# Up blocks of a decoder layer's MLP: one 512-column matmul over the high and low part of x in four of seven products

## The chip, the core and the metric

The kernel runs on one core of one Trainium2 chip. The metric is the device time of one execution in microseconds. Engines are named as in the profile: PE is TensorE's matmul side and PEld its weight-load side, DVE is VectorE, ACT is ScalarE, POOL is GpSimd and SP is SyncE, which issues most DMAs. L883 is line 883 of the kernel's source.

## What is computed

A decoder layer over 512 tokens of width 2048 in float32: differential attention and an mLSTM branch in parallel, a gated merge, a cross-attention, and an MLP. The change touches only the first half of the MLP:

```python
hf = rms_norm(x, norm_mlp[l])
x = x + jnp.square(jax.nn.relu(hf @ w_up[l])) @ w_down[l]   # w_up 2048 x 8192, w_down 8192 x 2048
return rms_norm(x, norm_final)
```

## The kernel before

**Precision.** Each float32 operand of a matmul is split into a high part of type float32r and a low part, the rest. A product is then three matmuls: high by high, high by low, low by high (w_hi x_hi, w_hi x_lo, w_lo x_hi), summed in PSUM. ACT writes a weight's high part (`unit_split_hi`, L883, tile `fhi`), DVE its low part (`unit_split_lo`, L1406, tile `flo`).

**Up stage.** Sixteen up blocks each make 512 of the 8192 hidden features for all 512 tokens. A block is a Strassen product of 2 x 2 quarters: seven products, in PE's order P1, P2, P6, P7, P5, P4, P3. Each product is two units (u = 0, 1), so that a block has 14 units, n = 0 to 13. A unit has two halves (m) of four steps (i) of three matmuls: 24 matmuls, each with a 128x128 weight tile as the stationary operand and 256 columns of x as the moving one. So a block has 336 matmuls. DVE also makes the weight sums of the Strassen scheme (`weight_sum`, L1427).

**Rings and order.** `fhi` and `flo` have four buffers: ACT's split of unit n waits until PE has used unit n-4 (`unit_used`), DVE's waits for ACT's, and PE's unit n waits for DVE's (`unit_lo`). Weights come by SP, four loads of 1 MB a block, each issued when DVE has split unit 9, 10, 11 or 12 of the block before (`load_next`).

**Reads of PSUM.** P1, P6 and P5 add up in one bank, P3 follows in it; P7 and P4 share another, P2 has its own (`up_bank`). ACT copies the running sums after P1, P6 and P7 to SBUF (`product_read`, L1279, ahead of its units 5, 9 and 11). DVE adds such a copy to a bank after P2, P5 and P4 (`hidden`, L2017, ahead of its units 7, 13 and 1 of the next block), giving the quarters C11, C22 and C21 of the hidden features. The fourth, C12, is read by ACT with its Relu straight from P3's bank (`feature`, L1291, at n = 3 of the next block). ACT squares all four. The features are then summed (`feature_sum`, L2029), split (`operand_hi`, L1304, and `operand_lo`, L2035) and stored to DRAM by a DMA on ACT's queue.

**Down stage.** Sixteen down blocks take them back (`side_P`) as the stationary operand, with 512 columns of w_down as the moving one (L2615 to L2619). DVE adds each product to the output (`land`, L2091), and from the third product of a block on PE waits for the landing before the last (`pair_free`). Operands of the last up block are made during the first down block.

Of the kernel before, what the change touches and what calls it, by code (L numbers as in the profile page):

```python
# [34 lines left out]
KD = D // P  # L35
# [11 lines left out]
BLK = 512  # L47
# [12 lines left out]
B_ABR, B_MBR, B_OUT, B_CQ, B_CO, B_FF = 18, 22, 26, 30, 31, 35  # L60
# [13 lines left out]
UP_FRESH = ("P1", "P2", "P7")  # L74
UNITS = 14
RING = 4
N_UP = 16
# [7 lines left out]
STAGES = 3  # L85

# [72 lines left out]
def operands_until(b, by):  # L159

    return 8 + b.of(7, 1 - 7 * by + 7 if isinstance(b.turn, int) and b.of(1) == N_UP - 1 and by == 1 else 7 - 7 * by)


def stage(b, name):
# [38 lines left out]
def hybrid_layer(nc, x, mem, norm_mix, w_in, b_igate, b_fgate, conv_w, conv_b, lam_q1, lam_k1, lam_q2, lam_k2,  # L203
# [11 lines left out]
    def const(name, shape, dt=F32):  # L215
# [51 lines left out]
    A = RAW + 64 * KB  # L267
# [32 lines left out]
    S = R2 + 32 * KB + 256  # L300
# [37 lines left out]
    t1_hi, t1_lo = (at(f"t1_{n}", S + (2 + 8 * i) * KB, [P, 8, 256], F32R) for i, n in enumerate(("hi", "lo")))  # L338
    t2_hi, t2_lo = (at(f"t2_{n}", R + 8 * i * KB, [P, 8, 256], F32R) for i, n in enumerate(("hi", "lo")))
    t3_hi, t3_lo = (at(f"t3_{n}", A + (16 + 8 * i) * KB, [P, 8, 256], F32R) for i, n in enumerate(("hi", "lo")))  # L340
    t1_f, t3_f = at("t1_f", S + 10 * KB, [P, 8, 256]), at("t3_f", A + 24 * KB, [P, 8, 256])
    x_operand = {"P1": (b11_hi, b11_lo), "P2": (x_low[:, 0, 0], x_low[:, 0, 1]), "P3": (x_low[:, 1, 0], x_low[:, 1, 1]),
                 "P7": (t3_hi, t3_lo), "P6": (t2_hi, t2_lo), "P5": (t1_hi, t1_lo), "P4": (x_top_r[:, :, 0], x_top_r[:, :, 1])}

    staged = [at(f"staged{i}", R2 + 4 * i * KB, [P, 2, BLK], F32R) for i in range(STAGES)]
# [20 lines left out]
    assert 3648 + MH * (MV + 1) * 4 <= 9 * KB  # L366


    acc = [nc.alloc_psum_tensor(f"acc{m}", [P, BLK], F32) for m in range(4)]
    aux = [nc.alloc_psum_tensor(f"aux{m}", [P, BLK], F32) for m in range(4)]  # L370


    gates_dram = nc.dram_tensor("gates_scratch", [9, P, 4 * SEQ], F32).ap()
# [71 lines left out]
    def freed(blk, m, turn=0):  # L445

        return turn + (uses_before(blk, m) + 1)
# [14 lines left out]
    def up_bank(b, name):  # L462

        if name in ("P7", "P4"):
            return acc[3]
        return acc[2] if name == "P2" else acc[b.first % 2]

    def ring(b, n):

# [81 lines left out]
    def cols(k, n=P):  # L551
        return slice(k * n, (k + 1) * n)
# [310 lines left out]
    def _(act):  # L863
# [405 lines left out]

        def product_read(b, name):  # L1270

            k = ("P1", "P6", "P7").index(name)
            act.wait_ge(unit_used, b.units(2 * PRODUCTS.index(name) + 2))
            if isinstance(b.turn, int) and b.of(1) == 0:
                if k == 0:
                    act.wait_ge(x2_stored, 64)
            else:
                act.wait_ge(dve_read, b.of(3, (1, 3, 2)[k] - 3))
            nc.scalar.activation((xc1, xc2, xv1)[k][:], up_bank(b, name)[:], ACT.Copy).then_inc(act_read, 1)  # L1279
# [33 lines left out]
        def operands_at(b, n):  # L1313

            for name in operand_list(b):
                if OPERAND_POS[name] == n - 1:
                    store_operand(b, name)
            if n == 0:
                feature(b, 1)
            if n == 3:  # L1320
                feature(b, 2)
                feature(b, 3)
            for name in operand_list(b):
                if OPERAND_POS[name] == n:
                    operand_hi(b, name)
# [69 lines left out]
    def _(dve):  # L1395
# [612 lines left out]
        def hidden(b, name):  # L2008

            k = ("C11", "C22", "C21").index(name)  # L2010
            done, bank, add, c = (("P2", up_bank(b, "P2"), xc1, c11[b.first % 2]), ("P5", up_bank(b, "P5"), xv1, c22),
                                  ("P4", up_bank(b, "P4"), xc2, c21))[k]
            dve.wait_ge(unit_used, b.units(2 * PRODUCTS.index(done) + 2))
            dve.wait_ge(act_read, b.of(3, (1, 3, 2)[k]))
# [151 lines left out]
    def _(pe):  # L2166
# [391 lines left out]
        def up_unit(b, n, hooks=None):  # L2558

            first = isinstance(b.turn, int) and b.of(1) == 0  # L2560
            name, u = PRODUCTS[n // 2], n % 2
            pe.wait_ge(unit_lo, b.units(n + 1))
            if u == 0:
                if name == "P1":
                    if first:
                        pe.wait_ge(bank_free[0], freed(B_CO + 3, 0))
                    elif not isinstance(b.turn, int) or b.of(1) > 1:
                        pe.wait_ge(hid_ready, b.of(8, -16 + 7))
                elif name == "P2" and not first:
                    pe.wait_ge(dve_read, b.of(3, -3 + 1))  # L2570
                elif name == "P7" and not first:
                    pe.wait_ge(dve_read, b.of(3, -3 + 3))
                elif name in ("P6", "P5", "P4"):
                    pe.wait_ge(act_read, b.of(3, ("P6", "P5", "P4").index(name) + 1))
                elif name == "P3":
                    pe.wait_ge(dve_read, b.of(3, 2))
            if first:
                pe.wait_ge(x_part, x_parts(f"{name} lo" + (" " + "ab"[u] if name in ("P1", "P2", "P3") else "")))
            x_hi, x_lo = x_operand[name]
            w_hi, w_lo = (f[ring(b, n)][:].rearrange("p (k n) -> p k n", k=4) for f in (fhi, flo))  # L2580
            for m in range(2):
                bank = up_bank(b, name)[:, 256 * m:256 * (m + 1)]
# [12 lines left out]
        def down_unit(b, n):  # L2595
# [4 lines left out]
            if u == 0:  # L2600
                if d % 2 == 0 and name in ("P1", "P5"):
                    h, loads = (0, 4) if name == "P1" else (1, 3)
                    pe.wait_ge(side_loaded[i_][h], b.turn * (b.per * 4 * loads) + (SUM_LOADS[i_][h] * 16 + (d // 4 + 1) * 16 * loads))
                p = PRODUCTS.index(name)
                if isinstance(b.turn, int) and b.of(1) == N_UP + 1 and p < 2:
                    pe.wait_ge(dve_read, 3 * N_UP)
                    pe.wait_ge(hid_ready, 8 * N_UP - 1)
                if p >= 2:
                    pe.wait_ge(pair_free, b.pairs(p - 1))
            a_hi, a_lo = sides[i_][name][:, 0], sides[i_][name][:, 1]  # L2610
# [88 lines left out]
```

## Time and profile before

| | |
|---|---|
| median of 3 runs | 2786.38 us (2786.22 to 2786.72) |
| the profiled execution | 2785.64 us |
| its span in the profile | 2783.8 us |
| PE busy | 2741.3 us, 98% |
| DVE busy | 1902.1 us, 68% |
| ACT busy | 1193.4 us, 43% |
| chain that ended last | PE 95%, DVE 2%, DMA 1%, ACT 1% |

The page's strip of busy tenths cuts the span in 40 slices of 69.6 us. The up stage runs from 1491 us to 2151 us, slices 22 to 31, and in its steady slices PE stands at 9, DVE at 8, ACT at 5 or 6. The duration that the profile gives to a matmul holds its way through the array, and neighbours overlap. What a matmul costs in a dense stream is therefore read from the distance between starts, not from its duration.

### The profile page before, as it was taken

What the parts mean: (1) busy time and instruction counts of PE and PEld (TensorE: products, weight loads), DVE (VectorE), ACT (ScalarE), POOL (GpSimd) and SP (SyncE); (2) the same over time, 40 slices, a digit from 0 to 9 for tenths busy, and PEclk for the clock granted to TensorE, in tenths of its full rate; (3) what the DMA queues carried; (4) which work ended last, traced back from release to release, by engine and by line L of the source; (5) the groups of instructions that cost most, each with busy time, mean ns of one, the idle gap of its engine ahead of it and who ended that gap; (6) DMA issues with size and microseconds to landing.
All of it is one profiled execution on the core that took longest, in us unless ns stands there. A gap on an engine that the chain in (4) does not pass through costs nothing.

```text
span 2783.8 us, 39187 instructions
## 1 busy us (share of the span) xinstructions
PE 2741.3 (98%) x14985; PEld 2374.6 (85%) x14985; DVE 1902.1 (68%) x2381; ACT 1193.4 (43%) x1587; POOL 55.1 (2%) x134
## 2 busy tenths in 40 slices
PE   8999999999999999999998999999999999999998
PEld 7888888888788888888877999999999788888887
DVE  6674354554567556532347888888887999999994
ACT  6342243343433223322346566665655433333333
POOL 1000000000000000000000000000000000000000
PEclk9999999999999999999999999999999999999999
DMA  7544223233342223542222555456558955556532
GB/s 274 186 177 152 91 90 119 92 105 136 135 168 91 91 99 101 188 173 92 89 64 94 192 205 204 168 206 212 180 181 318 375 199 196 212 211 226 198 137 104
DMA packets 172568, 454.42 MB, mean 163 GB/s; under 512 B 10697, under 2 KB 10810, under 8 KB 160314
## 3 DMA queue, kind: packets, MB, share of 16 engines
q1 hardware_dynamic: 138808, 375.49, 38.5%
q10 hardware_dynamic: 33666, 77.66, 7.2%
q8 instruction: 61, 1.00, 0.1%
q14 instruction: 33, 0.27, 0.0%
HBM read 367.13 MB, written 85.98 MB: 163 GB/s over the span
## 4 chain that ended last, share of the span: by engine, by line
PE 95%; DVE 2%; DMA 1%; ACT 1%; issue 0%; POOL 0%; ACTq 0%; POOLq 0%; DVEq 0%
PE acc L2193 14%; PE acc L2195 14%; PE acc L2194 14%; PE acc L2585 7%; PE acc L2588 7%; PE acc L2587 7%; PE aux L2615 3%; PE aux L2619 3%; PE aux L2617 3%; PE acc L2615 3%; PE acc L2617 3%; PE acc L2619 3%; PE acc L2301 1%; PE aux L2301 1%; PE acc L2303 1%; PE acc L2305 1%
## 5 line engine op out<-in xcount | busy, mean ns | idle before, releaser
L883 ACT ACTIVATE fhi<-flat 128x1024 fp32r<-128x1024 f32 x388 | 410.0, 1059 | 498.6 <-PE acc L2588 151.1
L1406 DVE TENSOR_TENSOR flo<-flat,fhi 128x1024 fp32r<-128x1024 f32 x388 | 472.2, 1220 | 117.7 <-ACT fhi L883 116.7
L1401 DVE TENSOR_TENSOR wlo<-raw,whi 128x2048 fp32r<-128x2048 f32 x112 | 256.6, 2291 | 317.9 <-ACT whi L871 316.9
L2193 PE MATMUL acc<-act_hi,whi 128*128 128x512 f32 x1088 | 432.7, 398 | 2.1 <-DVE vaug L1533 1.4
L2195 PE MATMUL acc<-act_hi,wlo 128*128 128x512 f32 x1088 | 425.0, 391 | 0.0
L2194 PE MATMUL acc<-act_lo,whi 128*128 128x512 f32 x1088 | 424.1, 390 | 0.0
L871 ACT ACTIVATE whi<-raw 128x2048 fp32r<-128x2048 f32 x112 | 213.8, 1909 | 307.6 <-PE acc L2195 287.0
L2193 PEld LDWEIGHTS acc<-act_hi,whi 128*128 128x128 f32 x1088 | 204.4, 188 | 45.9 <-issue 2.8
L2195 PEld LDWEIGHTS acc<-act_hi,wlo 128*128 128x128 f32 x1088 | 204.2, 188 | 43.9
L2194 PEld LDWEIGHTS acc<-act_lo,whi 128*128 128x128 f32 x1088 | 204.6, 188 | 39.5
L2585 PE MATMUL acc<-t_hi,fhi 128*128 128x256 f32 x768 | 218.3, 284 | 3.7 <-DVE flo L1406 3.7
L2587 PE MATMUL acc<-t_lo,fhi 128*128 128x256 f32 x768 | 217.9, 284 | 0.0
L2588 PE MATMUL acc<-t_hi,flo 128*128 128x256 f32 x768 | 217.9, 284 | 0.0
L2615 PE MATMUL aux<-fhi,side_P 128*128 128x512 f32 x448 | 175.4, 391 | 4.8 <-DVE x_half L2091 4.8
L2617 PE MATMUL aux<-flo,side_P 128*128 128x512 f32 x448 | 174.9, 390 | 0.0
L2619 PE MATMUL aux<-fhi,side_P 128*128 128x512 f32 x448 | 174.9, 390 | 0.0
L2615 PE MATMUL acc<-fhi,side_P 128*128 128x512 f32 x392 | 152.6, 389 | 0.0
L2617 PE MATMUL acc<-flo,side_P 128*128 128x512 f32 x392 | 152.5, 389 | 0.0
L2619 PE MATMUL acc<-fhi,side_P 128*128 128x512 f32 x392 | 152.5, 389 | 0.0
L2585 PEld LDWEIGHTS acc<-t_hi,fhi 128*128 128x128 f32 x768 | 148.1, 193 | 4.2 <-DVE flo L1406 4.2
L2585 PE MATMUL acc<-x_low,fhi 128*128 128x256 f32 x512 | 145.8, 285 | 5.3 <-DVE x_low L1967 4.0
L2587 PEld LDWEIGHTS acc<-t_lo,fhi 128*128 128x128 f32 x768 | 148.1, 193 | 0.0
(402 smaller groups left out, 5887.0 us busy)
## 6 DMA issues: line engine op xcount, KB each, us to landing
raw<-in_w_in SPq DMA_DIRECT2D x64, 1024.0 KB, 5.1
flat<-in_w_up SPq DMA_DIRECT2D x64, 1024.0 KB, 8.2
flat<-in_w_down SPq DMA_DIRECT2D x64, 1024.0 KB, 5.1
hid_scratch<-staged ACTq DMA_DIRECT2D x114, 512.0 KB, 6.4
side_P<-hid_scratch SPq DMA_DIRECT2D x56, 1024.0 KB, 8.0
flat<-in_w_in SPq DMA_DIRECT2D x16, 1024.0 KB, 5.8
raw<-in_w_out SPq DMA_DIRECT2D x16, 1024.0 KB, 5.1
sum_place<-sums_scratch SPq DMA_DIRECT2D x13, 1024.0 KB, 7.3
```

The costliest lines, as they stand in the source:

```text
L883: nc.scalar.activation(tiles(fhi[ring(b, n)][:], down), unit_source(b, down, n), ACT.Copy).then_inc(unit_hi, 1)
L1401: nc.vector.tensor_tensor(wlo[n % 2][:], raw[n % 4][:], whi[n % 2][:].bitcast(F32), ALU.subtract).then_inc(lo_ready, 1)
L1406: nc.vector.tensor_tensor(tiles(flo[ring(b, n)][:], down), unit_source(b, down, n), tiles(fhi[ring(b, n)][:], down).bitcast(F32), ALU.subt ...
L2193: nc.tensor.matmul(dst, s_hi, v_hi, start=first, stop=False)
L2194: nc.tensor.matmul(dst, s_hi, v_lo, start=False, stop=False)
L2195: ins = nc.tensor.matmul(dst, s_lo, v_hi, start=False, stop=last)
L2585: nc.tensor.matmul(bank, w_hi[:, i, cols(m)], x_hi[:, k, :], start=name in UP_FRESH and n % 2 == 0 and m == 0 and i == 0, stop=False, skip ...
L2587: nc.tensor.matmul(bank, w_hi[:, i, cols(m)], x_lo[:, k, :], start=False, stop=False, skip_group_check=True)
L2588: ins = nc.tensor.matmul(bank, w_lo[:, i, cols(m)], x_hi[:, k, :], start=False, stop=u == 1 and i == 3, skip_group_check=True)
L2615: nc.tensor.matmul(bank[:], a_hi[:, k, cols(m)], w_hi[:, i, :], start=k == 0 and name in FRESH, stop=False, skip_group_check=True)
L2617: nc.tensor.matmul(bank[:], a_hi[:, k, cols(m)], w_lo[:, i, :], start=False, stop=False, skip_group_check=True)
L2619: ins = nc.tensor.matmul(bank[:], a_lo[:, k, cols(m)], w_hi[:, i, :], start=False, stop=k == 3, skip_group_check=True)
```

## The change

In P2, P3, P4 and P5 the two matmuls with the weight's high part (w_hi x_hi and w_hi x_lo, 256 columns each) become one of 512 columns: its moving operand is x's high and low part, two stretches of 256 columns, and its output a whole PSUM bank, the low part's columns in the second half. P1, P6 and P7 keep three matmuls. Each product now takes two banks, one for each half m. The second halves are added at the reads: after P2, P5 and P4 DVE adds first the sum half and the copy, then the low half (one more instruction, which waits for the first). For C12 ACT now copies P3's sum half to SBUF at n = 3, DVE adds the low half at n = 4 (`last_hidden`), and ACT takes Relu and square at n = 5. The tiles `t1` and `t3` are laid side by side for it, and `up_bank` uses the `aux` banks as well.

```diff
+MERGED = ("P2", "P3", "P4", "P5")
+READS = ("C11 h", "C11", "C22 h", "C22", "C21 h", "C21", "C12")
...
+    acc_pair = [nc.alloc_psum_tensor(f"acc{m}", [P, 2, BLK], F32) for m in range(2)]
+    aux_pair = [nc.alloc_psum_tensor(f"aux{m}", [P, 2, BLK], F32) for m in range(2)]
...
         if name in ("P7", "P4"):
-            return acc[3]
-        return acc[2] if name == "P2" else acc[b.first % 2]
+            return aux_pair[0]
+        return aux_pair[1] if name == "P2" else acc_pair[b.first % 2]
...
-            k = ("P1", "P6", "P7").index(name)
+            k = ("P1", "P6", "P7", "P3").index(name)
...
-            if k < 3:
-                act.wait_ge(dve_read, b.of(3, k + 1))
-                nc.scalar.activation(c[:], c[:], ACT.Relu).then_inc(hid_ready, 1)
-            else:
-                act.wait_ge(unit_used, b.units(UNITS))
-                if not isinstance(b.turn, int) or b.of(1):
-                    act.wait_ge(side_lo, b.of(7, 8))
-                nc.scalar.activation(c[:], up_bank(b, "P3")[:], ACT.Relu).then_inc(hid_ready, 1)
+            act.wait_ge(dve_read, reads(b, ("C11", "C22", "C21", "C12")[k]))
+            nc.scalar.activation(c[:], c[:], ACT.Relu).then_inc(hid_ready, 1)
...
             if n == 3:
                 feature(b, 2)
+                product_read(b, "P3")
+            if n == 5:
                 feature(b, 3)
...
-            nc.vector.tensor_tensor(c[:], bank[:], add[:], ALU.add).then_inc(dve_read, 1)
+            nc.vector.tensor_tensor(in_halves(c), up_result(b, done), in_halves(add), ALU.add).then_inc(dve_read, 1)
+            dve.wait_ge(dve_read, reads(b, name + " h"))
+            nc.vector.tensor_tensor(in_halves(c), up_low(b, done), in_halves(c), ALU.add).then_inc(dve_read, 1)
+
+        def last_hidden(b):
+
+            dve.wait_ge(act_read, b.of(4, 4))
+            nc.vector.tensor_tensor(in_halves(c12), up_low(b, "P3"), in_halves(c12), ALU.add).then_inc(dve_read, 1)
...
             if n == 1:
                 hidden(b, "C21")
+            if n == 4:
+                last_hidden(b)
...
-                    nc.tensor.matmul(bank, w_hi[:, i, cols(m)], x_hi[:, k, :], start=name in UP_FRESH and n % 2 == 0 and m == 0 and i == 0,
-                                     stop=False, skip_group_check=True)
-                    nc.tensor.matmul(bank, w_hi[:, i, cols(m)], x_lo[:, k, :], start=False, stop=False, skip_group_check=True)
+                    fresh = name in UP_FRESH and u == 0 and i == 0
+                    if name in MERGED:
+                        nc.tensor.matmul(both, w_hi[:, i, cols(m)], x_both[name](k), start=fresh, stop=False, skip_group_check=True)
+                    else:
+                        nc.tensor.matmul(bank, w_hi[:, i, cols(m)], x_hi[:, k, :], start=fresh, stop=False, skip_group_check=True)
+                        nc.tensor.matmul(bank, w_hi[:, i, cols(m)], x_lo[:, k, :], start=False, stop=False, skip_group_check=True)
                     ins = nc.tensor.matmul(bank, w_lo[:, i, cols(m)], x_hi[:, k, :], start=False, stop=u == 1 and i == 3,
                                            skip_group_check=True)
```

## Rows read from the trace of the kernel before

**Rows 1.** The page: busy time of each engine, and its chain by engine.
```profile
PE 2741.3 (98%) x14985; PEld 2374.6 (85%) x14985; DVE 1902.1 (68%) x2381; ACT 1193.4 (43%) x1587; POOL 55.1 (2%) x134
...
PE 95%; DVE 2%; DMA 1%; ACT 1%; issue 0%; POOL 0%; ACTq 0%; POOLq 0%; DVEq 0%
```
**Rows 2.** Stretches (from:to, us): busy us and instructions of each engine, clock, DMA.
```profile
1490.00:1530.00 40.00, 30.97 (x228) 30.04 (x227) 37.40 (x30) 28.15 (x37) 0.00 (x0) 0.91 0.09 30
...
1600.00:1700.00 100.00, 100.00 (x836) 100.00 (x835) 84.95 (x91) 61.21 (x79) 0.00 (x0) 1.00 0.60 207
1823.40:1863.72 40.32, 40.32 (x338) 40.32 (x337) 34.37 (x37) 24.74 (x33) 0.00 (x0) 1.00 0.56 197
```
**Rows 3.** Timeline of PE, steady up block (start, us, operation): 48 starts between these.
```profile
1800.04 0.28 PE L2585 MATMUL acc<-t_hi,fhi 128*128 128x256 f32 x1
...
1805.80 0.28 PE L2585 MATMUL acc<-t_hi,fhi 128*128 128x256 f32 x1
```
**Rows 4.** Timeline of PE, steady down block: 48 starts between these.
```profile
2299.43 0.39 PE L2615 MATMUL acc<-fhi,side_P 128*128 128x512 f32 x1
...
2310.32 0.39 PE L2615 MATMUL acc<-fhi,side_P 128*128 128x512 f32 x1
```
**Rows 5.** Groups by line of the whole trace: count, busy us, mean ns, idle before.
```profile
L2585 PE MATMUL acc<-t_hi,fhi 128*128 128x256 f32 x768 | 218.3, 284 | 3.7 <-DVE flo L1406 3.7
...
L2585 PE MATMUL acc<-x_low,fhi 128*128 128x256 f32 x512 | 145.8, 285 | 5.3 <-DVE x_low L1967 4.0 <-DVE flo L1406 1.3
```
**Rows 6.** Waits from 1530 to 2150 us (total, times, longest): the two longest.
```profile
ACT fhi L883 <- PE acc L2588: 161.1, 124, 1.9
DVE flo L1406 <- ACT fhi L883: 80.6, 120, 1.7
```
**Rows 7.** Timeline of DVE, a steady block: reads of PSUM, and splits and their waits.
```profile
1801.44 0.68 DVE L2017 TENSOR_TENSOR c<-acc,xc 128x512 f32<-128x512 f32 x1
1802.05 1.21 DVE L1406 TENSOR_TENSOR flo<-flat,fhi 128x1024 fp32r<-128x1024 f32 x1
...
1823.40 0.68 DVE L2017 TENSOR_TENSOR c<-acc,xc 128x512 f32<-128x512 f32 x1
1824.01 1.23 DVE L1406 TENSOR_TENSOR flo<-flat,fhi 128x1024 fp32r<-128x1024 f32 x1
...
1833.05 1.23 DVE L1406 TENSOR_TENSOR flo<-mix,fhi 128x1024 fp32r<-128x1024 f32 x1 [0.92 <-ACT fhi L883]
```
**Rows 8.** Timeline of PE: first matmul of P6, unit 4, in that block.
```profile
1839.99 0.28 PE L2585 MATMUL acc<-t_hi,fhi 128*128 128x256 f32 x1
```
**Rows 9.** Timeline of DVE, first up block: an instruction that waits for the one before it.
```profile
1503.52 1.21 DVE L1945 TENSOR_TENSOR x_top<-x_low_f,t_f 128x1024 f32<-128x1024 f32 x1
1504.77 1.23 DVE L1945 TENSOR_TENSOR x_top<-x_low_f,x_top 128x1024 f32<-128x1024 f32 x1
1506.03 1.23 DVE L1967 TENSOR_TENSOR x_low<-x_low_f,x_low 128x1024 fp32r<-128x1024 f32 x1
```
**Rows 10.** Timeline of DVE, first up block, around the read of C11.
```profile
1524.12 0.68 DVE L2017 TENSOR_TENSOR c<-acc,xc 128x512 f32<-128x512 f32 x1
1524.72 1.21 DVE L1406 TENSOR_TENSOR flo<-flat,fhi 128x1024 fp32r<-128x1024 f32 x1
...
1533.28 2.36 DVE L1406 TENSOR_TENSOR flo<-flat,fhi 128x1024 fp32r<-128x1024 f32 x2
```
**Rows 11.** Timeline of PE there: units 7 and 10 of the first up block.
```profile
1525.98 0.39 PE L2585 MATMUL acc<-t_hi,fhi 128*128 128x256 f32 x1 [0.44 <-DVE flo L1406]
...
1534.71 0.28 PE L2585 MATMUL acc<-x_top_r,fhi 128*128 128x256 f32 x1
```
**Rows 12.** Waits of SP's queue, 2075 to 2200 us.
```profile
SPq L711 <- PE acc L2588: 19.7, 1, 19.7
```
**Rows 13.** Timeline of ACT at the start of the down stage.
```profile
2156.09 1.06 ACT L883 ACTIVATE fhi<-flat 128x1024 fp32r<-128x1024 f32 x1 [6.61 <-DMA flat<-in_w_down]
...
2159.39 1.05 ACT L883 ACTIVATE fhi<-mix 128x1024 fp32r<-128x1024 f32 x1
```
**Rows 14.** Timeline of PE there, its longest wait.
```profile
2165.50 0.47 PE L2615 MATMUL aux<-fhi,side_P 128*128 128x512 f32 x1 [3.40 <-DVE x_half L2091]
```
**Rows 15.** The stretch of that wait, columns as in rows 2.
```profile
2160.00:2170.00 10.00, 6.60 (x24) 4.96 (x23) 9.53 (x12) 5.09 (x8) 0.00 (x0) 0.85 1.01 424
```

More of the change, by code:

```diff
@@ L161, in operands_until, with reads @@
     return 8 + b.of(7, 1 - 7 * by + 7 if isinstance(b.turn, int) and b.of(1) == N_UP - 1 and by == 1 else 7 - 7 * by)
+def reads(b, name, by=0):
+    return b.of(len(READS), READS.index(name) + 1 - len(READS) * by)
 def stage(b, name):
@@ L366, in hybrid_layer @@
     assert 3648 + MH * (MV + 1) * 4 <= 9 * KB
-    acc = [nc.alloc_psum_tensor(f"acc{m}", [P, BLK], F32) for m in range(4)]
-    aux = [nc.alloc_psum_tensor(f"aux{m}", [P, BLK], F32) for m in range(4)]
+    acc_pair = [nc.alloc_psum_tensor(f"acc{m}", [P, 2, BLK], F32) for m in range(2)]
+    aux_pair = [nc.alloc_psum_tensor(f"aux{m}", [P, 2, BLK], F32) for m in range(2)]
+    acc = [acc_pair[m // 2][:, m % 2] for m in range(4)]
+    aux = [aux_pair[m // 2][:, m % 2] for m in range(4)]
     gates_dram = nc.dram_tensor("gates_scratch", [9, P, 4 * SEQ], F32).ap()
@@ L464, in up_bank, with up_result, up_low, in_halves @@
         if name in ("P7", "P4"):
-            return acc[3]
-        return acc[2] if name == "P2" else acc[b.first % 2]
+            return aux_pair[0]
+        return aux_pair[1] if name == "P2" else acc_pair[b.first % 2]
+    def up_result(b, name):
+        return up_bank(b, name)[:, :, 0:256]
+    def up_low(b, name):
+        return up_bank(b, name)[:, :, 256:512]
+    def in_halves(t):
+        return t[:].rearrange("p (m n) -> p m n", m=2)
     def ring(b, n):
@@ L1276, in product_read @@
                     act.wait_ge(x2_stored, 64)
-            else:
-                act.wait_ge(dve_read, b.of(3, (1, 3, 2)[k] - 3))
-            nc.scalar.activation((xc1, xc2, xv1)[k][:], up_bank(b, name)[:], ACT.Copy).then_inc(act_read, 1)
+            elif k == 3:
+                act.wait_ge(side_lo, b.of(7, 8))
+            else:
+                act.wait_ge(dve_read, reads(b, ("C11 h", "C21 h", "C22 h")[k], 1))
+            nc.scalar.activation(in_halves((xc1, xc2, xv1, c12)[k]), up_result(b, name), ACT.Copy).then_inc(act_read, 1)
         def feature(b, k):
             c = (c11[b.first % 2], c22, c21, c12)[k]
-            if k < 3:
-                act.wait_ge(dve_read, b.of(3, k + 1))
-                nc.scalar.activation(c[:], c[:], ACT.Relu).then_inc(hid_ready, 1)
-            else:
-                act.wait_ge(unit_used, b.units(UNITS))
-                if not isinstance(b.turn, int) or b.of(1):
-                    act.wait_ge(side_lo, b.of(7, 8))
-                nc.scalar.activation(c[:], up_bank(b, "P3")[:], ACT.Relu).then_inc(hid_ready, 1)
+            act.wait_ge(dve_read, reads(b, ("C11", "C22", "C21", "C12")[k]))
+            nc.scalar.activation(c[:], c[:], ACT.Relu).then_inc(hid_ready, 1)
             act.wait_ge(hid_ready, b.of(8, 2 * k + 1))
@@ L2010, in hidden @@
             k = ("C11", "C22", "C21").index(name)
-            done, bank, add, c = (("P2", up_bank(b, "P2"), xc1, c11[b.first % 2]), ("P5", up_bank(b, "P5"), xv1, c22),
-                                  ("P4", up_bank(b, "P4"), xc2, c21))[k]
+            done, add, c = (("P2", xc1, c11[b.first % 2]), ("P5", xv1, c22), ("P4", xc2, c21))[k]
             dve.wait_ge(unit_used, b.units(2 * PRODUCTS.index(done) + 2))
-            dve.wait_ge(act_read, b.of(3, (1, 3, 2)[k]))
+            dve.wait_ge(act_read, b.of(4, (1, 3, 2)[k]))
             if not isinstance(b.turn, int) or b.of(1) > (k == 0):
                 dve.wait_ge(side_lo, operands_until(b, 2 if k == 0 else 1))
-            nc.vector.tensor_tensor(c[:], bank[:], add[:], ALU.add).then_inc(dve_read, 1)
+            nc.vector.tensor_tensor(in_halves(c), up_result(b, done), in_halves(add), ALU.add).then_inc(dve_read, 1)
[4 more added lines that the diff above has]
+            nc.vector.tensor_tensor(in_halves(c12), up_low(b, "P3"), in_halves(c12), ALU.add).then_inc(dve_read, 1)
         def feature_sum(b, name):
@@ L2565, in up_unit @@
                     if first:
-                        pe.wait_ge(bank_free[0], freed(B_CO + 3, 0))
+                        for m in range(2):
+                            pe.wait_ge(bank_free[m], freed(B_CO + 3, m))
                     elif not isinstance(b.turn, int) or b.of(1) > 1:
                         pe.wait_ge(hid_ready, b.of(8, -16 + 7))
-                elif name == "P2" and not first:
-                    pe.wait_ge(dve_read, b.of(3, -3 + 1))
+                elif name == "P2" and first:
+                    pe.wait_ge(x2T_hi, KD)
+                elif name == "P2":
+                    pe.wait_ge(dve_read, reads(b, "C11", 1))
                 elif name == "P7" and not first:
-                    pe.wait_ge(dve_read, b.of(3, -3 + 3))
+                    pe.wait_ge(dve_read, reads(b, "C21", 1))
                 elif name in ("P6", "P5", "P4"):
-                    pe.wait_ge(act_read, b.of(3, ("P6", "P5", "P4").index(name) + 1))
+                    pe.wait_ge(act_read, b.of(4, ("P6", "P5", "P4").index(name) + 1))
                 elif name == "P3":
-                    pe.wait_ge(dve_read, b.of(3, 2))
+                    pe.wait_ge(dve_read, reads(b, "C22"))
             if first:
@@ L2605, in down_unit @@
                 if isinstance(b.turn, int) and b.of(1) == N_UP + 1 and p < 2:
-                    pe.wait_ge(dve_read, 3 * N_UP)
+                    pe.wait_ge(dve_read, len(READS) * N_UP)
                     pe.wait_ge(hid_ready, 8 * N_UP - 1)
+                if isinstance(b.turn, int) and b.of(1) == N_UP and p < 2:
+                    pe.wait_ge(dve_read, len(READS) * (N_UP - 1) + READS.index(("C11", "C21")[p]) + 1)
                 if p >= 2:
```

8 lines of the change are left out of this document (5 added, 3 removed).

## The prediction

> **What bounds the kernel now.** I read the page first: PE is busy for 98% of the span and makes 95% of the chain that ended last [rows 1]. Next come the stretches of time. In a hundred microseconds of the up stage PE has no gap at all, at full clock, while DVE is busy for 85 us and ACT for 61 [rows 2]. The list of waits confirms it: from 1530 to 2150 us no row says that PE waited; the long rows are ACT waiting for PE to free a ring buffer (161 us) and DVE waiting for ACT (81 us) [rows 6]. So in the steady up stage the time is the number of matmuls times the distance between their starts. Whatever the other engines do costs nothing until it uses up their lead over PE. Idle PE exists only at the two ends of the stage: the rows of the first up block name DVE as releaser [rows 5, 11], and 3.40 us go at the start of the down stage [rows 14].
>
> **What the merge removes.** A matmul's cost is the distance of starts. With 256 columns, 48 matmuls take 1805.80 - 1800.04 = 5.76 us, 120.0 ns each [rows 3]. With 512 columns, 48 take 2310.32 - 2299.43 = 10.89 us, 226.9 ns each [rows 4]; the reading is coarse to 0.01 us, and the whole difference of 256 columns, 106.9 ns, is what 256 columns take at 2.4 GHz (106.7). So I take 226.7. Both sizes stand 13.3 ns above columns / 2.4 GHz: that much goes with each pair of weight load and matmul, not with its columns. One matmul of 512 in place of two of 256 saves 240.0 - 226.7 = 13.3 ns. The durations in the groups (284 ns against 390) would suggest 178 ns, which is wrong, since neighbours overlap [rows 5]: 768 times 284 ns is the busy time there, but the starts lie 120 ns apart.
>
> Merged steps: four products, two units, two halves, four steps is 64 a block, times 16 blocks is 1024. Saving: 1024 x 13.3 ns = 13.65 us, or 0.85 us of a block's 40.32 [rows 2], where it is all on PE's path. The bounds of this term: nothing, if a moving operand of two stretches costs what two matmuls cost (every matmul of this size in the trace reads one stretch), and 13.65 us if it costs what the down stage's does. I take the upper one, since the array sees 512 columns behind one weight load either way.
>
> The Trainium skill (TensorE: Matmul & The Clock Gate, "Back-to-back issue gap") gives the gap of an isolated warm matmul as N / 2.4 ns plus about 2.5. By that the merge would save 2.5 ns x 1024 = 2.6 us only. Here 256 columns show 120.0 ns, not 109.2, and the sum goes by the rows.
>
> **What the merge adds on DVE.** Four instructions a block: a second add for C11, C22 and C21, and `last_hidden`. A read of PSUM is 0.68 us long and the next instruction starts 0.61 us after it [rows 7]. An instruction that must wait for the one before it starts 0.03 to 0.04 us after its end: 1.25 and 1.26 us from start to start where the duration is 1.21 and 1.23 [rows 9]. So a pair costs 0.71 + 0.61, of which 0.71 is new. Three such and 0.61 for C12 make 2.7 us a block, 43 us over the stage. Bounds: 0.6 us each (2.4), and 1.2 us each (4.8), the length of a DVE instruction of twice the elements, in case a view over two banks is slow. I take 2.7, nearest to the PSUM reads. DVE is busy for 34.37 of 40.32 us [rows 2], so 37.1 of the new 39.47. That is 94%, and it still fits.
>
> It also fits in time, not just in sum. Split 7 starts at 1802.05 and ends at 1803.26 [rows 7]. Unit 4 of the block starts on PE at 1839.99 [rows 8]; unit 7 of the block before starts 40.32 - 8.64 = 31.68 us earlier, at 1808.31. DVE's lead is 5.05 us there. At unit 4 it is 1839.99 - 1834.28 = 5.7 us [rows 7, 8]. Even if no idle moment of DVE took up the new work, 2.7 us would fit in the smallest lead. DVE idles between the C21 add and the C11 add, 0.92 us before split 4 for one [rows 7], so it will be late by a microsecond or two at units 6 to 9 and no more. PE sees nothing of it: cost 0. With the cover gone it would be 2.7 us a block.
>
> **What it adds on ACT.** P3 is copied first (0.6 us), and Relu and square of C12 move from n = 3 to n = 5. Queued behind them on ACT are the operand of P2 and split 6, which start up to 1.3 us later; DVE's S1 and split 6 wait for those. ACT is busy for 24.7 of 40.3 us [rows 2]. The lead of 5 us covers this too: cost 0. The loads that SP issues behind DVE's splits 9 to 12 shift with DVE by up to 2 us. The steady stage has no wait of ACT for them among the long rows [rows 6], and one of a microsecond would again stop at the ring. PE's new waits (C21 read before P2 of the first down block, the x2 transposes before P2 of the first up block, a second bank before its P1) are on things done earlier anyway. PSUM reads never touch the bank that PE is filling. Cost 0.
>
> **The first up block.** Here DVE is behind. Its split 7 ends at 1525.93 and PE starts unit 7 at 1525.98, after a wait [rows 10, 11]. The new C11 add stands just ahead of it: +0.7 us. Split 10 ends about 1534.46 [rows 10] and unit 10 starts at 1534.71 [rows 11], so PE cannot pull that back by faster matmuls. Lost: 0.5 to 0.7 us of delay, and the 32 merges of P2 and P5, which end in waits (0.43 us). I take 1.1.
>
> **The start of the down stage.** PE waits 3.40 us there for a landing on DVE [rows 14], behind ACT's split 3, which waited 6.61 us for a load [rows 13]. That load lies in a stretch of transfers at 424 GB/s [rows 15] which SP started when PE had finished P1 of the last up block [rows 12]. All 64 merges of that block come after that moment, so PE arrives 0.85 us earlier at a gate that the DMA holds: 0.85 us is given back. Against it, Relu and square of C12 leave the way of ACT's split 4 (2159.39 in [rows 13]) and a copy comes in: about 0.35 us sooner. Net 0.5 us lost, between 0 and 1.5. After PE's gap the granted clock is at its lower level for part of this stretch (0.85 on average over 10 us, which takes 10 x 0.15 = 1.5 us of work) [rows 15]. A shorter gap could spare that piece, and another gap could bring one more: 1.5 us in either direction.
>
> **Sum.** 13.65 - 1.1 - 0.5 = 12.0 us. The profiled execution took 2785.64 us, which gives 2773.6. The median of the runs is 0.74 us above it: 2774.4 us.
>
> **Rivals.**
> 1. The merge saves little. Each stretch of the moving operand pays the 13.3 ns, not each matmul. For it: nothing in the trace reads two stretches. Against it: the constant is equal at 256 and 512 columns, as a cost of the weight load would be. Then PE gains nothing and the first block still loses 0.7: 2787.1 us. In a milder form the stretch pays four fifths and the matmul one: 2.7 us saved, about 2784.5 us. The Trainium skill's rule (TensorE: Matmul & The Clock Gate, "Back-to-back issue gap"), with its 2.5 ns a matmul, comes to nearly the same as the milder form. Chances 0.05 and 0.03.
> 2. DVE becomes the bound, and the kernel is slower. Mechanism: each of DVE's seven reads over two banks (three were there, four are new) takes longer than today's 0.61 us. DVE has 39.47 - 34.37 + 3 x 0.61 = 6.9 us a block for all seven, so it becomes the bound from 0.99 us a read on, and the kernel is slower than before from 1.1 us on (0.85 us more a block). At 1.22 us, twice today's, a block is 34.37 - 1.83 + 8.54 + 0.3 = 41.4 us: 1.1 us x 16 more than now, 2803 us. For it: DVE has only 6 us of idle time a block. Against it: the elements and the partitions are the same. Chance 0.04.
> 3. DVE's average fits but its bursts do not. Splits, sums, C12 and both C11 adds meet at units 4 to 8, ACT is late with split 6, and PE waits some 0.3 us a block: 5 us in all, 2779 us. For it: DVE at 94%. Against it: a lead of 5 us. Chance 0.08.
> 4. The pieces at the lower clock go: 1.5 us at the start of the down stage, and as much of the 3.6 us in the first up block (0.91 over 40 us) [rows 2]. That is 1.5 to 3 us less, 2771.4 to 2772.9. Chance 0.05. That they grow by 1.5 us (2776) is inside my own case.
>
> **How the numbers follow.** My case has 0.75, with a range of its own from 2772.5 to 2777.5. To leave out no more than 2 in 10, the range goes over rival 3 and most of rival 4: 2771.5 to 2779.5. A measurement of this kernel tells about 0.2%, 5.6 us, from no change, which is 2780.8. Faster by more: my case, rivals 3 and 4, 0.88. Within: rival 1, and a larger form of rival 3, 0.08. Slower by more: rival 2, 0.04.
>
> **What would show it.** PE should have 14985 - 1024 = 13961 matmuls, and in a merged unit starts 227 and 120 ns apart in turn. A steady block should be 39.47 us from C11 read to C11 read, with 272 matmuls. If it is 40.3, rival 1 holds; if it is above 40.5 with PE waiting for `flo`, rival 2. DVE should be at 37 us a block, its waits for ACT's `fhi` down from 5.2 us a block (81 us in 620, [rows 6]) to under 3, and PE should have no wait row from 1530 to about 2137 us. The second add of a pair should be 0.68 us long. Unit 7 of the first block should start 0.7 us later. The gap at the start of the down stage should be 3.9 us, give or take one. The prediction fails if PE shows waits inside the steady blocks, or if a matmul of two stretches is not as fast as one of one.

## The result and the profile after

The changed kernel takes 2781.54 us (median of 19 runs, 2779.99 to 2783.68) against 2786.53 us (19 runs, 2785.32 to 2788.07). The ratio is 0.9982, with an interval of 0.9975 to 0.9989: 5.0 us faster. 12.0 us were forecast, and 2781.5 us lies above the range that ends at 2779.5.

The page of the changed kernel, same parts as [rows 1]:

```profile
span 2779.7 us, 37203 instructions
...
PE 2734.9 (98%) x13961; PEld 2320.1 (83%) x13961; DVE 1940.8 (70%) x2445; ACT 1200.6 (43%) x1603; POOL 55.1 (2%) x134
...
PE 93%; DVE 3%; DMA 2%; ACT 1%; issue 1%; POOL 0%; ACTq 0%; POOLq 0%; DVEq 0%
```

PE has 1024 matmuls fewer, as it should, and DVE 64 instructions more. The stretches of time, columns as in [rows 2]:

```profile
1490.00:1530.00 40.00, 30.73 (x202) 28.45 (x201) 36.13 (x29) 28.34 (x38) 0.00 (x0) 0.87 0.07 27
...
1600.00:1700.00 100.00, 100.00 (x690) 92.74 (x689) 92.30 (x102) 62.19 (x82) 0.00 (x0) 1.00 0.60 208
...
1822.09:1861.97 39.88, 39.88 (x275) 36.90 (x274) 36.80 (x41) 25.11 (x34) 0.00 (x0) 1.00 0.55 199
```

PE is still without a gap. DVE is at 36.80 us a block. The last row is one block, from C11 read to C11 read, and it is 39.88 us long where 39.47 was forecast and 40.32 stood in [rows 2]. The list of waits from 1530 to 2137 us again has no row of PE; DVE's wait for ACT is down from the 80.6 us of [rows 6]:

```profile
DVE flo L1429 <- ACT fhi L908: 38.7, 71, 1.0
```

So PE waits for nothing, and yet its blocks are too long. Its timeline in a merged unit shows why (start, duration, operation):

```profile
1818.52 0.40 PE L2621 MATMUL aux<-x_top_r,fhi 128*128 128x512 f32 x1
1818.75 0.28 PE L2625 MATMUL aux<-x_top_r,flo 128*128 128x256 f32 x1
1818.87 0.40 PE L2621 MATMUL aux<-x_top_r,fhi 128*128 128x512 f32 x1
1819.11 0.28 PE L2625 MATMUL aux<-x_top_r,flo 128*128 128x256 f32 x1
1819.23 0.40 PE L2621 MATMUL aux<-x_top_r,fhi 128*128 128x512 f32 x1
1819.47 0.28 PE L2625 MATMUL aux<-x_top_r,flo 128*128 128x256 f32 x1
1819.58 0.40 PE L2621 MATMUL aux<-x_top_r,fhi 128*128 128x512 f32 x1
```

Three pairs take 1819.58 - 1818.52 = 1.06 us, 353.3 ns a pair. Read start by start in ns from the trace, 233 + 117, 241 + 120 and 236 + 113 ns repeat all through the merged units. The sum of the two sizes as they stand in uniform streams is 226.7 + 120.0 = 346.7. Three matmuls of 256 took 360. So a merge saves 6.7 ns, half of the 13.3 forecast. x_top_r (P4) is a moving operand in one contiguous piece, x_low and t1 (P2, P3, P5) are two pieces, and both show the same spacings. So P4's operand is not the two stretches that the change was said to read in all four products. In x_low three pairs take 2105.81 - 2104.75 = 1.06 us too:

```profile
2104.75 0.40 PE L2621 MATMUL acc<-x_low,fhi 128*128 128x512 f32 x1
...
2105.81 0.40 PE L2621 MATMUL acc<-x_low,fhi 128*128 128x512 f32 x1
```

Where the 4.1 us between the two profiled executions (2785.64 and 2781.54 us) went, from the starts of the first matmul of each block:

| stretch | before | after | difference | forecast |
|---|---|---|---|---|
| up to the up stage (code unchanged) | 1491.27 | 1492.51 | +1.24 | 0 |
| first up block | 54.97 | 55.42 | +0.45 | +0.25 |
| 14 blocks after it | 564.48 | 558.23 | -6.25 | -11.9 |
| last up block | 40.31 | 40.89 | +0.58 | -0.85 |
| first down block | 45.63 | 45.46 | -0.17 | +0.5 |
| the rest | | | +0.05 | 0 |

The forecast column splits the sum of the prediction by stretch. The first row is spread between executions (see the second profiles below), and the medians, 5.0 us apart, are free of it.

### The profile page after: what moved, and what is told of

The parts are those of the page before. It is cut to its first block, busy times and chain, and to the rows that moved or that the text cites. A ratio compares the mean times of both kernels' runs of the same rounds, so it can differ in the third digit from the quotient of the medians.

```text
span 2779.7 us, 37203 instructions
## 1 busy us (share of the span) xinstructions
PE 2734.9 (98%) x13961; PEld 2320.1 (83%) x13961; DVE 1940.8 (70%) x2445; ACT 1200.6 (43%) x1603; POOL 55.1 (2%) x134
## 4 chain that ended last, share of the span: by engine, by line
PE 93%; DVE 3%; DMA 2%; ACT 1%; issue 1%; POOL 0%; ACTq 0%; POOLq 0%; DVEq 0%
PE acc L2224 14%; PE acc L2226 14%; PE acc L2225 14%; PE acc L2621 4%; PE acc L2625 4%; PE aux L2621 4%; PE aux L2654 3%; PE aux L2656 3%; PE aux L2658 3%; PE acc L2654 3%; PE acc L2656 3%; PE acc L2658 3%; PE aux L2625 3%; PE acc L2623 2%; PE acc L2624 2%; PE aux L2623 1%
## 5 line engine op out<-in xcount | busy, mean ns | idle before, releaser
L1429 DVE TENSOR_TENSOR flo<-mix,fhi 128x1024 fp32r<-128x1024 f32 x94 | 114.7, 1221 | 16.6 <-ACT fhi L908 16.6
L908 ACT ACTIVATE fhi<-mix 128x1024 fp32r<-128x1024 f32 x94 | 99.5, 1058 | 49.3 <-PE acc L2658 19.9
L2654 PEld LDWEIGHTS aux<-fhi,side_P 128*128 128x128 f32 x448 | 84.1, 188 | 25.3 <-issue 8.0
L2224 PE MATMUL acc<-br_hi,whi 128*128 128x512 f32 x256 | 101.5, 396 | 0.3 <-ACT moT L1160 0.3
L2224 PE MATMUL acc<-whi,act_hi 128*128 128x512 f32 x256 | 100.2, 392 | 0.0
L2226 PE MATMUL acc<-br_hi,wlo 128*128 128x512 f32 x256 | 99.9, 390 | 0.0
```

Of the source, the lines that this page charges most:

```text
L908: nc.scalar.activation(tiles(fhi[ring(b, n)][:], down), unit_source(b, down, n), ACT.Copy).then_inc(unit_hi, 1)
L1429: nc.vector.tensor_tensor(tiles(flo[ring(b, n)][:], down), unit_source(b, down, n), tiles(fhi[ring(b, n)][:], down).bitcast(F32), ALU.subt ...
L2224: nc.tensor.matmul(dst, s_hi, v_hi, start=first, stop=False)
L2226: ins = nc.tensor.matmul(dst, s_lo, v_hi, start=False, stop=last)
L2654: nc.tensor.matmul(bank[:], a_hi[:, k, cols(m)], w_hi[:, i, :], start=k == 0 and name in FRESH, stop=False, skip_group_check=True)
```

## The experiments

Block lengths are from the first matmul of one block to that of the next, in the middle of the up stage. W stands for a 512-column matmul and n for a 256-column one with the weight's low part.

**Order within the half.** The four W of a half first, then its four n (shortened):

```diff
-                for i in range(4):        # W n W n W n W n
-                    matmul(both, w_hi[i], x_both[name](k)); matmul(bank, w_lo[i], x_hi[k])
+                for i in range(4): matmul(both, w_hi[i], x_both[name](k))
+                for i in range(4): matmul(bank, w_lo[i], x_hi[k])
```

> The changed kernel with the order within a half of a merged unit turned round: first the four 512-column matmuls, then the four 256-column ones, in place of taking turns. In the changed kernel a merged pair takes 353.3 ns (the 512 one 236.7, the 256 one 116.7), not 346.7, and a steady block 39.88 us. Theory A, a cost at each change between the two sizes (6.67 ns for there and back): two changes a half are left of eight, so a block takes 39.47 + 16 x 0.0067 = 39.57 us, and the time falls by 0.31 us x 15.5 = 4.8 us to about 2776.7 us. Theory B, the 512-column matmul is slower in these units whatever its neighbour (two banks, a whole bank written and half of it again): 39.88 us, 2781.5 us as the changed kernel.

Measured: 2779.08 us (ratio to before 0.9972, 0.9961 to 0.9983), a block 39.73 us:

```profile
1825.60 0.28 PE L2627 MATMUL acc<-b_hi,fhi 128*128 128x256 f32 x1
...
1865.33 0.28 PE L2627 MATMUL acc<-b_hi,fhi 128*128 128x256 f32 x1
```

The order alone changes the time, with the same instructions on the same data. Theory B, a slow 512-column matmul whatever its neighbour, falls. But 39.73 is also not theory A's 39.57, so a fixed cost for each change of size does not hold either.

**Order within the unit.** Eight W over both halves, then eight n.

> The changed kernel with all eight 512-column matmuls of a merged unit first, over both halves, then its eight 256-column ones. Theory A (a cost at each change of size): one change there and back a unit, a block 39.47 + 8 x 0.0067 = 39.52 us, time about 2776 us, 0.8 below the order grouped by half. Theory B (slower whatever the neighbour): 39.88 us a block, 2781.5 us.

Measured: 2778.71 us (0.9968, 0.9956 to 0.9980), a block 39.63 us (1865.13 - 1825.51 = 39.62 in its timeline). A block is shorter again, still above 39.52; the medians, 0.4 us apart, do not tell the two orders apart. Behind the change from n to W the spacings are 233, 236, 228, 233, 231 and then 227 ns; behind the change back 113, 119 and then 120.

**The other half of the bank.** As changed, with n adding into the second half (shortened):

```diff
-                    ins = nc.tensor.matmul(bank, w_lo[:, i, cols(m)], x_hi[:, k, :], ...)
+                    target = up_bank(b, name)[:, m, 256:512] if name in MERGED else bank
+                    ins = nc.tensor.matmul(target, w_lo[:, i, cols(m)], x_hi[:, k, :], ...)
```

> The changed kernel, taking turns as it does, but the 256-column matmul with the weight's low part adds into the second half of the bank (the sum is the same, since the halves are added at the read). Theory C, what costs is that this matmul adds into the columns that the 512-column one has written first: the pair should fall to 346.7 ns, the block to 39.47 us, the time to 2775 us. Theory A (change of size): still 353.3 ns, 39.88 us, 2781.5 us.

Measured: 2782.43 us (0.9982, 0.9973 to 0.9991), a block 39.88 us, the spacings of the changed kernel to within a nanosecond. Whether n adds into the columns of the first or of the second half plays no part: theory C falls.

**The reads alone.** No merge, all else as changed (shortened):

```diff
-                        nc.tensor.matmul(both, w_hi[:, i, cols(m)], x_both[name](k), start=fresh, ...)
+                        nc.tensor.matmul(bank, w_hi[:, i, cols(m)], x_hi[:, k, :], start=fresh, ...)
+                        nc.tensor.matmul(up_bank(b, name)[:, m, 256:512], w_hi[:, i, cols(m)], x_lo[:, k, :], ...)
```

> The changed kernel's banks, reads, waits and adds, but no merge: the high by low product is a 256-column matmul of its own into the bank's second half, three matmuls a step in all units as before. It measures what the reads, the adds and the waits cost by themselves. My theory: PE's spacing is 120.0 ns, a steady block 40.32 us with no wait of PE, the losses are the first block (0.5 us, with the wait for x2's transposes) and the last one (PE waits about 1 us for the C22 adds): 2786.5 + 1 to 2 = 2788 us. If DVE at 92% were what holds the changed kernel at 39.88 us, a block here could not show 40.32 us with DVE's lead unchanged; it would show waits of PE for the low weights.

Measured: 2788.63 us against 2787.0 (1.0003, 0.9994 to 1.0012). The stretch of one block, columns as above, and the first row of its waits from 1535 to 2105 us:

```profile
1830.00:1870.32 40.32, 40.32 (x339) 40.32 (x338) 36.83 (x41) 25.17 (x33) 0.00 (x0) 1.00 0.55 195
```
```profile
ACT fhi L908 <- PE acc L2627: 83.4, 63, 1.8
```

DVE does all the new work (36.83 us a block) and PE does not notice: 40.32 us, no row of PE among the waits. So DVE is not what holds the changed kernel, and the reads cost at most the two ends of the stage: the first up block takes 55.71 us, 0.74 more than before. The medians differ by 1.6 us, which the interval of the ratio does not tell from nothing. One more rival falls with this run: here neighbouring matmuls of equal size take their operand from x's high and low part and write to the two halves of the bank in turn, and that costs nothing.

**All wide.** The low weights also take both halves of x, so that a merged unit is sixteen W.

> In the merged units the low weights also meet both halves of x (512 columns; this adds the product low by low, which the reference's arithmetic has and the other kernels leave out), so a merged unit is 16 matmuls of 512 columns, weights from fhi and flo in turn. If the cost is one of changing between sizes: 226.7 ns from start to start inside such units, a few slower ones behind each run of 256-column units. If 512 columns in two stretches, the two banks, or taking the weights from fhi and flo in turn cost by themselves: 236.7 ns. A block is then 17.3 + 8 x 3.63 = 46.3 us or 8 x 3.79 + 17.3 = 47.6 us, in either case about 100 us more in all than the changed kernel.

One run, 2877.75 us, a block 46.33 us. In the middle of a unit, and of one that reads x_low:

```profile
1865.05 0.39 PE L2621 MATMUL aux<-x_top_r,fhi 128*128 128x512 f32 x1
1865.28 0.39 PE L2626 MATMUL aux<-x_top_r,flo 128*128 128x512 f32 x1
1865.50 0.39 PE L2621 MATMUL aux<-x_top_r,fhi 128*128 128x512 f32 x1
1865.73 0.39 PE L2626 MATMUL aux<-x_top_r,flo 128*128 128x512 f32 x1
1865.96 0.39 PE L2621 MATMUL aux<-x_top_r,fhi 128*128 128x512 f32 x1
1866.18 0.39 PE L2626 MATMUL aux<-x_top_r,flo 128*128 128x512 f32 x1
1866.41 0.39 PE L2621 MATMUL aux<-x_top_r,fhi 128*128 128x512 f32 x1
...
1873.66 0.39 PE L2621 MATMUL acc<-x_low,fhi 128*128 128x512 f32 x1
...
1875.02 0.39 PE L2621 MATMUL acc<-x_low,fhi 128*128 128x512 f32 x1
```

Six in 1.36 us are 226.7 ns each, in one piece (x_top_r) and in two (x_low, t1), with weights from `fhi` and `flo` in turn. This clears the operand, the banks and the weights, and shows that the 226.7 ns of [rows 4] hold here, in a uniform stream. Behind an unmerged product the first five W take about 233, 236, 229, 232 and 231 ns here too, as in the order by unit. What costs is the mixture of sizes.

**Runs of sixteen.** The first unit of a merged product takes n first, the second W first (shortened):

```diff
+                if u == 0:
+                    narrow(name in UP_FRESH, False)   # eight n
+                    ins = wide(False)                 # eight W
+                else:
+                    wide(False)
+                    ins = narrow(False, True)
```

> The order grouped by unit, but the first unit of each merged product takes its 256-column matmuls first and the second its 512-column ones first, so that the 512-column runs are 16 long and there are four a block, not eight. Grouped by unit a block took 39.63 us, 0.16 us above the 39.47 without any cost of changing, 20 ns a run. Cost of changing: four runs, 0.08 us, a block 39.55 us, 0.08 us x 15.5 = 1.2 us less than grouped by unit, about 2777.5 us. If the cost were one of the unit or of the first access to a bank instead, the block stays at 39.63 us.

Measured: 2777.01 us (0.9965, 0.9951 to 0.9978), a block 39.55 us, as expected:

```profile
1825.05 0.28 PE L2649 MATMUL acc<-b_hi,fhi 128*128 128x256 f32 x1
...
1864.60 0.28 PE L2649 MATMUL acc<-b_hi,fhi 128*128 128x256 f32 x1
```

**Runs of two, and other orders.** W W n n W W n n in each half, first in a single run (2777.64 us).

> The changed kernel with two 512-column matmuls, then two 256-column ones, and so on, in each half of a merged unit. Taking turns cost 6.7 ns a pair of matmuls (26.7 ns a half, a block 39.88 us), groups of four 16.7 ns a half (39.73 us), groups of eight 20 ns a unit (39.63 us). Behind a change the 512-column ones were slow one by one (233, 236, 228, 233, 231, then 227 ns). If that tail is what costs, groups of two lie between: 20 to 24 ns a half, a block 39.79 to 39.85 us. If only the number of changes counted, at 6.7 ns each, it would be 13.3 ns a half, 39.68 us, below the groups of four.

A block takes 39.57 us, below both of my guesses:

```profile
1823.65 0.28 PE L2628 MATMUL acc<-b_hi,fhi 128*128 128x256 f32 x1
...
1829.41 0.63 PE L2620 MATMUL aux<-x_low,fhi 128*128 128x512 f32 x2
1829.88 0.39 PE L2623 MATMUL aux<-x_low,flo 128*128 128x256 f32 x2
1830.11 0.63 PE L2620 MATMUL aux<-x_low,fhi 128*128 128x512 f32 x2
1830.57 0.40 PE L2623 MATMUL aux<-x_low,flo 128*128 128x256 f32 x2
...
1863.22 0.28 PE L2628 MATMUL acc<-b_hi,fhi 128*128 128x256 f32 x1
```

W W n n takes 0.70 us, close to the uniform 0.693: the W are late (233, 236) and the n make it up (116, 112). A fixed tail of slow matmuls behind each change is no explanation, since the groups of four have the same number of matmuls and fewer changes and cost more. Three more orders were to tell run length, number of changes and place apart:

> Two 512-column matmuls (W), four of 256 (n), two W in each half of a merged unit, so that the runs across halves are four W and four n. Groups of four that begin with the half cost 16.7 ns a half (a block 39.73 us), groups of two 6.7 ns (39.57 us). If the length of the runs sets the cost: 39.73 us. If a half that begins with two W and then n is what is cheap, wherever the rest goes: about 39.6 us.

> W W W n n n W n in each half. If the length of the runs sets the cost (1: 6.7 ns a pair, 2: 3.3 ns a change there and back, 4: 16.7), three and one lie above the groups of two: 39.65 to 39.85 us. If the number of changes set it (two there and back a half, as with groups of two): 39.57 us.

> n n W W n n W W in each half: groups of two as in the run by twos, beginning with the 256-column ones. If groups of two are cheap by themselves, a block takes 39.57 us again; if it hangs on what stands at the start of a half, another value, up to 39.9 us.

Measured, in single runs: 2778.50, 2779.96 and 2776.59 us, with these blocks among all the orders:

| order in a half | block, us | above 39.47, ns a half |
|---|---|---|
| W n in turn (the change) | 39.88 | 26 |
| W W W W n n n n | 39.73 | 17 |
| W W W n n n W n | 39.68 | 13 |
| W W n n n n W W | 39.65 | 12 |
| eight W, eight n in a unit | 39.63 | 10 |
| W W n n W W n n | 39.57 | 7 |
| n n W W n n W W | 39.57 | 7 |
| runs of sixteen | 39.55 | 5 |

Narrow first is as good as wide first: the place in the half is not it. Three and one has as many changes as runs of two and costs twice as much: their number alone is not it either. The mirrored order's runs of four cost the full price (17 ns a half) inside the chain P5, P4, P3 and less at its first unit. Run length matters, but not in one direction: one is worst, two is good, four is worse than two, sixteen is best. The weight loads do not tell why: in the trace of the changed kernel and in the all-wide one a load is 0.19 us long and starts with the matmul before it. What in the chip makes it so was not found, and stays open.

**By twos, timed.**

> The order by twos (W W n n W W n n), timed. Its steady block is 39.57 us against 39.88 us of the changed kernel, 39.55 us of the order with runs of sixteen and 40.32 us of the kernel before. So 0.31 x 15.5 = 4.8 us below the changed kernel: 2776.5 to 2777.5 us, as the order with runs of sixteen (2777.0).

Measured: 2776.26 us against 2786.13 (0.9965, 0.9952 to 0.9979), 9.9 us less than before. That and the runs of sixteen cannot be told apart.

**The last up block.** On the runs of sixteen, the C22 adds move from ahead of DVE's split of unit 13 to right behind its split of unit 12, ahead of the operand that waits for a store (shortened):

```diff
-                if n == 13:
+                if n == 12:                       # behind the split of unit 12, ahead of its operand
                     hidden(b, "C22")
-                dve.wait_ge(side_lo, operands_until(b, 2 if k == 0 else 1))
+                dve.wait_ge(side_lo, operands_until(b, 2 if k == 0 else 1) - (k == 1))
```

> The order of the run before, and DVE reads C22 ahead of its unit 12, not ahead of unit 13, so that the read no longer stands behind the operand of P3, which in the last up block waits for a store in the crowded stretch. My theory of the last block: PE's wait of 0.8 to 1.1 us in front of P3 goes, 1 us less at the start of the down stage, perhaps given back there, since that stage waits for a load. Steady blocks as before the move (39.55 us). Time 2776.5 to 2777.5 us. If the wait has another cause, it stays in the trace.

In the changed kernel DVE's timeline is this, ahead of P3 in the last up block:

```profile
2139.09 0.69 DVE L2064 TENSOR_TENSOR staged<-c,staged 128x512 fp32r<-128x512 f32 x1 [2.66 <-ACT staged L1325]
2139.93 0.69 DVE L2039 TENSOR_TENSOR c<-acc,xv 128x512 f32<-128x512 f32 x1
2140.65 0.69 DVE L2041 TENSOR_TENSOR c<-acc,c 128x512 f32<-128x512 f32 x1
```
```profile
PE acc L2621 <- DVE c L2041: 0.8, 1, 0.8
```

DVE waits 2.66 us for ACT, which waits for a store; then come the two adds of C22, and PE's P3 waits for the second. With the adds moved, this wait is gone and the last up block is 39.55 us like the others. But the time is 2777.39 us (0.9965, 0.9951 to 0.9979), not less. PE's waits in the down stage grow, from 4.7 us (the longest 2.8) to 5.6:

```profile
2155.52 0.77 PE L2680 MATMUL aux<-fhi,side_P 128*128 128x512 f32 x1 [3.60 <-DVE x_half L2122]
2176.65 0.47 PE L2680 MATMUL aux<-fhi,side_P 128*128 128x512 f32 x1 [2.00 <-DVE x_half L2122]
```

So of the 0.9 us that the last block won (40.46 to 39.55), 0.9 were given back at the wait behind the load. The first down block takes 48.60 us in this profile, not the 45.62 of the runs of sixteen. The 2 us beyond the 0.9 go with a lower granted clock, which falls there differently from one execution to the next (see below): 0.90 and 0.93 in these two stretches, where the runs of sixteen have 1.00, and that takes 1.7 us of work.

```profile
2170.00:2180.00 10.00, 8.00 (x32) 6.22 (x31) 7.69 (x10) 5.05 (x7) 0.00 (x0) 0.90 0.84 334
2180.00:2190.00 10.00, 10.00 (x43) 8.23 (x42) 10.00 (x12) 4.45 (x5) 0.00 (x0) 0.93 0.93 320
```

**The first up block.** The C11 adds of that block moved behind the tight stretch, on top (shortened):

```diff
-                if n == 7:
+                if n == (11 if first else 7):
                     hidden(b, "C11")
```

> On top of that, in the first up block alone the C11 adds move from ahead of DVE's unit 7 to ahead of its unit 11 (and ACT's Relu and square of it from unit 9 to unit 12). My theory of the first block: the wait of PE before unit 7 (0.5 us in the changed kernel) goes and unit 7 starts 1.3 us sooner after unit 4, so the first block is about 1 us shorter: 1 us less in all, 2775.5 to 2776.5 us. If the first block is held by something else behind unit 7, its end does not move.

Measured: 2776.74 us (0.9962, 0.9948 to 0.9976). The first block shrinks from 55.24 to 53.93 us, unit 7 comes 10.2 us after unit 4 in place of 11.4, and PE's wait is gone: the cause is confirmed. The first down block takes 48.27 us, and of the 1.3 us only 0.3 to 0.6 show in the median, within the spread.

**Second profiles** of both kernels, unchanged.

> The kernel before, unchanged, for a second profile. It tells how much of the 1.24 us by which the changed kernel enters the up stage later (1492.51 against 1491.27 us, in code that the change leaves alone) is the spread between executions. All the other profiles enter it between 1491.6 and 1493.1 us. If it is spread, this one enters in the same band; if the change did it, at 1491.3 us again.

> The changed kernel, unchanged, for a second profile. Steady blocks should take 39.88 us again, and the first and the last up block and the first down block should show how much they vary with the places at which the lower clock falls: in the ten profiles so far the last up block and the first down block together took 86.0 to 86.4 us or 87.5 to 88.2 us.

The kernel before enters the up stage at 1491.42 us, below the band, and the changed one at 1491.20, below it too: so the 1.24 us were spread, and not the change, though not as I had laid it out. Steady blocks are 40.32 and 39.88 us again. The last up block and the first down block together took 85.94 us in the first profile of the kernel before and 88.04 in the second, 86.35 and 87.70 in those of the changed kernel. The second profiles of both have more time at the lower clock there. For the changed kernel, first profile and second:

```profile
2160.00:2170.00 10.00, 9.01 (x38) 7.16 (x39) 10.00 (x12) 4.98 (x7) 0.00 (x0) 1.00 1.01 420
```
```profile
2160.00:2170.00 10.00, 10.00 (x39) 8.06 (x39) 10.00 (x13) 5.12 (x6) 0.00 (x0) 0.85 1.00 411
...
2180.00:2190.00 10.00, 10.00 (x37) 8.09 (x38) 9.89 (x12) 5.28 (x6) 0.00 (x0) 0.83 0.80 263
```

## Why the prediction was wrong

**The step that failed** is the first term: "Saving: 1024 x 13.3 ns = 13.65 us". The two spacings were right, each for a stream of its own size: 120.0 and 226.7 ns, seen again in the unmerged units (on average) and in the all-wide run. What failed was adding them for a stream in which they take turns: 353.3 ns a pair in place of 346.7. Over the 14 blocks between first and last this is 6.25 us won, not 11.9, and that is 5.7 of the 7 us missed. That the mixture of sizes costs this is shown by the orders; what in the chip makes it cost is open. I had drawn the bounds of this term from what a two-piece operand might cost. That was not the cause, and the cause was in none of the rivals. Rival 3's time, 2779 us, came nearest, but the waits of PE that it rests on do not exist; rival 1's cause, the two pieces, is refuted by the all-wide run.

The Trainium skill (TensorE: Matmul & The Clock Gate, "Back-to-back issue gap") says that in a stream of weight loads and matmuls the spacing is set by both, pipelined. The traces are in line with it as far as they go: a matmul's spacing hangs on its neighbours, and the 256-column one took 112 to 121 ns in the merged units, by the order. No run here shows which part the weight loads have in that. The section's sustained figure for 512 columns, about 131 ns, is not seen here (226.7), nor is the isolated gap of N / 2.4 + 2.5.

**DVE and ACT: cost 0.** Right. DVE's busy time is 36.80 us a block (37.1 forecast), the second add 0.69 us, its wait for ACT 2.5 us a block (38.7 in 607; under 3 forecast), and the reads-only run shows 40.32 us with no wait of PE. The average alone would not have told this; the lead did. Rivals 2 and 3 did not occur.

**The first block.** Right in mechanism: unit 7 starts 0.74 us later against the block's start (0.7 forecast), and moving the adds takes it away. The block lost 0.45 us, 0.25 forecast. The reads alone cost it 0.74 us, so its merges gave back only 0.29. P5's merges were expected to end in a wait; no wait of PE is left in this block behind unit 7, and at 6.7 ns each the 48 merges of P5, P4 and P3 make 0.32 us. One wait was costed at nothing and was there, PE's for x2's transposes in front of P2:

```profile
1503.43 0.47 PE L2621 MATMUL aux<-x_low,fhi 128*128 128x512 f32 x1 [3.21 <-ACT x_low_f L1268]
```

It vanished in the next wait: unit 3 starts 16.13 us into the block in both kernels.

**The start of the down stage.** That time won before it is given back was right, and the moved reads show it. Wrong was where the loss would appear: P3's wait for the read of C22, which is there before the change and now covers a second add, is not among the waits that the prediction lists, so it was put at nothing. That holds in the steady blocks, but in the last one DVE stands behind a store. The two blocks together lost 0.41 us where -0.35 was forecast. The first gap in the down stage is 2.7 us, not 3.9, but the waits there together grew, before and after:

```profile
PE aux L2615 <- DVE x_half L2091: 4.8, 4, 3.4
```
```profile
PE aux L2654 <- DVE x_half L2122: 6.0, 5, 2.7
```

Against this, the kernel before has a stretch at the lower clock there [rows 15], and the first profile of the changed one has none, so the first down block's -0.17 us is the net of the two.

**The range** (2771.5 to 2779.5) left no room for the merge saving half, though it is the one number that everything hangs on, and was taken from two uniform streams that the change does not have.

## What to carry to other kernels

A matmul's spacing read from a uniform stream did not hold in a mixed one here. When a change mixes sizes, leave room for half the gain, and try the order of the matmuls: by twos or in long runs it gave back 0.31 to 0.33 of the 0.41 us a block that the mixture cost here, about 5 us in all, with the same instructions. And an engine at 92% was harmless here, with a lead of 5 us over the bound engine before the change; the places where the lead is gone (first block, last block) must be costed one by one.

## What the runs showed that was not expected

- Single 512-column matmuls between 256-column ones: 353.3 ns a pair, 1.9% above the sum; in twos 0.5% above it, (39.57 - 17.28) us / 32 = 0.697 us for four against 0.693; in fours 1.2% above it, (39.73 - 17.28) / 16 = 1.403 us for eight against 1.387. 17.28 us are the six unmerged units of a block.
- The timing of such a mixture is exact: the same three pairs of spacings repeat through a unit, and two profiles of the changed kernel agree on 39.88 us.
- After PE's gaps at the start of the down stage the granted clock fell to its lower level (1.2 GHz) for a part of the time in some executions and not in others of the same kernel. The last up block and the first down block together took 85.9 to 86.7 us or 87.7 to 88.2 us in the profiles of all the kernels but the all-wide one. This is as large as the effects at the ends of the stage, so they can be told in a trace but hardly in a median.
